# Layer entry with the small parts of the token tiles on VectorE, turned tile 3 in front of the first weight unit, and the constants loaded behind tile 1

### Which function is being tuned?

```python
def reference(x, ...):
    for l in range(DEPTH):                       # DEPTH = 2
        x = x + mixer_block(rmsnorm(x, norm_mix[l]), w_in[l], ...)   # proj = h @ w_in, heads, @ w_out
        x = x + hier_moe(rmsnorm(x, norm_ffn[l]), ...)               # 32 experts, top 2
    return rmsnorm(x, norm_final)

def rmsnorm(x, g):
    return x * lax.rsqrt(jnp.mean(x * x, axis=-1, keepdims=True) + EPS) * g
```

### Which lines change?

The loads are issued as tile 0, tile 1, constants, gains, tile 2, tile 3. GpSimd no longer subtracts; VectorE does so for all four tiles. Both engines get a new order, a different one for each layer. In layer 0 all four tiles are normalised before the first turned tile is taken out; in both layers the first weight unit is rounded by ScalarE between two tiles, and VectorE takes out turned tile 3 ahead of its last subtractions.

```diff
@@ SyncE
-            for t in range(NT):
+            def load_x(t):
                 sp.dma_start(x[:, t, :], x_in[0, t * P:(t + 1) * P, :]).then_inc(x_loaded[t], 16)
+            load_x(0)
+            load_x(1)
             sp.dma_start(cst[:, :], const[:, 0:N_CONST]).then_inc(const_loaded, 16)
             for l in range(DEPTH):
                 sp.dma_start(par_all[:, l, 0:4 * KD], gains[l, :, :]).then_inc(gains_loaded, 16)
+            load_x(2)
+            load_x(3)
@@ GpSimd
-            def rest_of_x(l, t):
-                pool.wait_ge(x_upper_ready, l * NT + t + 1)
-                passed(pool)
-                cols = slice(t * P, (t + 1) * P)
-                pool.tensor_tensor(x_rest_r[:, :, cols], x_rest[:, :, cols], trn_r[:, :, cols].bitcast(F32),
-                                   ALU.subtract).then_inc(x_split, 1)
-            for t in range(NT - 1):
-                rest_of_x(0, t)
...
-                if l:
-                    for t in range(NT - 1):
-                        rest_of_x(l, t)
@@ ScalarE
-                for t in range(NT):
-                    x_rms(l, t)
-                    if t == 2:
-                        if l == 0:
-                            act.wait_ge(gains_loaded, 16 * DEPTH)
-                        x_tile(l, 0)
-                for t in range(1, NT - 1):
-                    x_tile(l, t)
-                upper_part(l, 0)
-                x_tile(l, NT - 1)
+                x_rms(l, 0)
+                x_rms(l, 1)
+                if l == 0:
+                    x_rms(l, 2)
+                    x_rms(l, 3)
+                    act.wait_ge(gains_loaded, 16 * DEPTH)
+                    x_tile(l, 0)
+                    x_tile(l, 1)
+                    upper_part(l, 0)
+                else:
+                    x_square(l, 2)
+                    upper_part(l, 0)
+                    rsqrt(l, 1 + 2, 1, at=2)
+                    x_tile(l, 0)
+                    x_rms(l, 3)
+                    x_tile(l, 1)
+                x_tile(l, 2)
+                x_tile(l, 3)
@@ VectorE
-                for t in range(NT):
+                def x_turned(t):
+                    turned(l, "h", "g_mix", t, out=x_rest)
+                for t in range(NT - 1):
                     root_of_x(l, t)
                     normalise(t)
-                    if l == 0 and t == 1:
-                        v.wait_ge(gains_loaded, 16 * DEPTH)
-                    if t:
-                        turned(l, "h", "g_mix", t - 1, out=x_rest)
-                rest_of_weights(l, 0)
-                turned(l, "h", "g_mix", NT - 1, out=x_rest)
-                rest_of_x(l, NT - 1)
+                    if l and t == 1:
+                        x_turned(0)
+                if l == 0:
+                    root_of_x(l, 3)
+                    normalise(3)
+                    v.wait_ge(gains_loaded, 16 * DEPTH)
+                    x_turned(0)
+                    x_turned(1)
+                    rest_of_x(l, 0)
+                    x_turned(2)
+                    rest_of_x(l, 1)
+                    rest_of_weights(l, 0)
+                    x_turned(3)
+                else:
+                    x_turned(1)
+                    mean_of_x(l, 3)
+                    rest_of_x(l, 0)
+                    inverse_root(l, 1 + 3, 1, at=3)
+                    normalise(3)
+                    x_turned(2)
+                    rest_of_x(l, 1)
+                    x_turned(3)
+                    rest_of_weights(l, 0)
+                rest_of_x(l, 2)
+                rest_of_x(l, 3)
```

More of the change, by code:

```diff
@@ L874, in down_out, with x_square @@
                 act.wait_ge(E.y_ready, CREDIT + n + 1)
-            def x_rms(l, t):
+            def x_square(l, t):
                 act.wait_ge(x_loaded[t], 16)
@@ L880, in x_rms @@
                 act.activation(nat[:, t, :], x[:, t, :], ACT.Square, accum_out=st[:, 2, t:t + 1]).then_inc(squared, 1)
+            def x_rms(l, t):
+                x_square(l, t)
                 rsqrt(l, 1 + t, 1, at=t)
@@ L1977, in summed, with mean_of_x @@
                 ins.then_inc(combined, 1)
-            def root_of_x(l, t):
+            def mean_of_x(l, t):
                 if t == 0:
@@ L1986, in root_of_x @@
                     summed(l, t + 1)
+            def root_of_x(l, t):
+                mean_of_x(l, t)
                 inverse_root(l, 1 + t, 1, at=t)
```

### What does the profiler show before the change?

The page is one execution under the profiler, slowest core; times in us unless marked ns, Lnnn a source line. Parts: engine busy times, 40 slices in busy tenths (PEclk is TensorE's granted clock), DMA queues, the critical chain, the costliest instruction groups (busy, mean ns, idle before and its releaser), DMA issues.

```text
span 1744.0 us, 25375 instructions
## 1 busy us (share of the span) xinstructions
PE 1579.2 (91%) x10238; PEld 1107.4 (63%) x10238; DVE 746.3 (43%) x1492; ACT 385.1 (22%) x855; POOL 177.2 (10%) x129
## 2 busy tenths in 40 slices
PE   5999989999999988888789999889999999889885
PEld 4886967775666645645468778668755666545552
DVE  4434576345433323323453454762553333233224
ACT  5232445420000000000242325553100000000012
POOL 2000050010000000000210003301100000000001
PEclk8999989989999999999989999889899999999998
DMA  7991100378999999999833111021799999999995
GB/s 265 198 237 50 49 1 4 142 289 331 421 421 421 420 421 421 421 421 421 344 126 104 45 49 49 1 106 66 286 422 421 421 420 421 421 421 420 422 419 213
DMA packets 97008, 477.34 MB, mean 274 GB/s; under 512 B 12194, under 2 KB 32674, under 8 KB 47744
## 3 DMA queue, kind: packets, MB, share of 16 engines
q1 hardware_dynamic: 86736, 447.13, 63.1%
q0 software_dynamic: 10160, 28.58, 6.3%
HBM read 453.40 MB, written 30.15 MB: 277 GB/s over the span
## 4 chain that ended last, share of the span: by engine, by line
PE 60%; SPq 14%; DMA 11%; DVE 8%; ACT 4%; issue 2%; POOL 0%; POOLq 0%; DVEq 0%; ACTq 0%
PE bank L1151 21%; SPq L605 14%; PE bank L1309 13%; PE bank L1332 7%; DMA ring<-w_up 6%; PE bank L1297 5%; PE bank L1207 2%; DVE ring_r L1566 2%; DMA trn<-w_down 2%; DMA region_qk<-w_down 2%; PE bank L1275 2%; PE bank L1250 1%; PE bank L1193 1%; PE bank L1452 1%; DVE work L1566 1%
## 5 line engine op out<-in xcount | busy, mean ns | idle before, releaser
L1309 PE MATMUL bank<-ring,work 128*64 128x256 f32 x3456 | 394.6, 381 | 35.7 <-DMA ring<-w_up 16.9
L1309 PEld LDWEIGHTS bank<-ring,work 128*64 128x64 f32 x3456 | 245.0, 137 | 176.6 <-issue 32.5
L1151 PE MATMUL bank<-ring_r,trn_r 128*128 128x384 f32 (+3 forms) x768 | 207.7, 354 | 9.3 <-DVE ring_r L1566 5.0
L1949 DVE COPY work<-bank 128x256 f32<-128x256 f32 x64 | 27.2, 425 | 440.6 <-PE bank L1318 440.6
L1151 PE MATMUL bank<-ring_r 128*128 128x512 f32 (+3 forms) x512 | 184.6, 361 | 0.0
L1151 PE MATMUL bank<-trn_r,ring_r 128*128 128x512 f32 x512 | 171.2, 407 | 11.6 <-DVE ring_r L1566 11.5
L1151 PEld LDWEIGHTS bank<-ring_r,trn_r 128*128 128x128 f32 x768 | 140.4, 193 | 21.5 <-issue 6.4
L1566 DVE TENSOR_TENSOR ring_r<-ring,ring_r 128x1024 fp32r<-128x1024 f32 (+3 forms) x64 | 70.0, 1106 | 140.2 <-ACT ring_r L823 140.1
L1297 PE MATMUL bank<-work_r,nat_r 128*128 128x256 f32 x512 | 123.5, 283 | 0.0
L1151 PEld LDWEIGHTS bank<-trn_r,ring_r 128*128 128x128 f32 x512 | 97.5, 190 | 37.6 <-DVE ring_r L1566 14.4
L1935 DVE RECIPROCAL work<-work 128x256 f32<-128x256 f32 x64 | 112.2, 1753 | 2.2
(11 more groups left out here) (219 smaller groups left out, 2040.6 us busy)
## 6 DMA issues: line engine op xcount, KB each, us to landing
ring<-w_up SPq DMA_DIRECT2D x64, 2048.0 KB, 32.7
ring<-w_gate SPq DMA_DIRECT2D x44, 2048.0 KB, 31.4
region_qk<-w_down SPq DMA_DIRECT2D x22, 2048.0 KB, 32.9
ring<-w_down SPq DMA_DIRECT2D x22, 2048.0 KB, 32.8
v_log<-w_gate SPq DMA_DIRECT2D x20, 2048.0 KB, 32.9
trn<-w_down SPq DMA_DIRECT2D x20, 2048.0 KB, 33.6
ybuf<-zeros POOLq DMA_DIRECT2D x2, 4096.0 KB, 30.7
ring<-w_out SPq DMA_DIRECT2D x4, 2048.0 KB, 7.8
```

What stands on the lines that cost most here:

```text
L1151: ins = pe.matmul(dst, lhs, rhs, start=start and n == 0, stop=stop and n == 2)
L1309: ins = pe.matmul(dst[half * CAP:(half + 1) * CAP, 0:256], xt[:, k, column:column + CAP], w[:, h, j, half * 256:(half + 1) * 256], start=k ...
L1949: v.tensor_copy(hidt, bank[5][:, 0:256]).then_inc(E.hidt_ready, 1)
```

### How fast was the old version?

| | before |
|---|---|
| time, median of 3 (lowest to highest) | 1742.15 us (1736.24 to 1746.12) |
| the profiled execution: time, span | 1745.83 us, 1744.0 us |
| granted TensorE clock, mean | 0.964 |
| busy PE / DVE / ACT / POOL | 1579.2 / 746.3 / 385.1 / 177.2 us |
| first projection matmul (L1151), layer 0 | 28.10 us |
| first projection matmul (L1151), layer 1 | 888.25 us |

### Did it help?

Change in run time: -0.43%.

| | before | after |
|---|---|---|
| median of 12 runs each (lowest to highest) | 1742.64 us (1736.24 to 1746.93) | 1736.42 us (1731.25 to 1740.26) |
| ratio, with its 95% interval | | 0.9957 (0.9945 to 0.9969) |
| the profiled execution: time, span | 1745.83, 1744.0 us | 1734.89, 1733.1 us |
| busy POOL | 177.2 us | 162.1 us |
| first projection matmul, layer 0 | 28.10 us | 23.99 us |

The two medians differ by 6.2 us. By the ratio of the runs the change takes 7.5 us off 1742.64 (1742.64 x 0.0043; 5.4 to 9.6 by the interval), which is under 0.5%. In the profiled executions the layer 0 entry gives 3.06 us (78.74 - 75.68) and the layer 1 entry, from the first sum to the 192 matmuls, 4.63 us (74.56 - 69.93), together 7.7 us. The whole spans differ by 10.9 us. The other 3.2 us lie outside the two entries and are smaller than the scatter shown at the end of the experiments.

What follows compares the result with a forecast made beforehand. At both layer entries TensorE waits for the last token tile and first weight unit to be split. Gains of 2.8 us (layer 0) and 1.9 (layer 1) sum to 4.7, from 1742.15 to about 1737.5 us, range 1731 to 1744.

Steps and rivals of the forecast that it cites:

- GpSimd's subtractions stretch VectorE's of the first weight unit: Layer 0 entry: VectorE's rest of the first weight unit took 2.76 us while GpSimd subtracted, against 1.23 with GpSimd idle.
- turned tile 3 stands behind that subtraction: Layer entries: turned tile 3 queued behind VectorE's first weight unit, leaving ScalarE idle 2.40 us in layer 0.
- layer 0 gains 2.8 us at the first matmul: Layer 0 entry: ScalarE done at 24.1, VectorE's last subtraction at 25.3 instead of 28.10, about 2.8 us earlier.
- the landing of tile 3: Layer 0 loads: issue at about 3.6 us plus a latency like the constants' 8.1 us, landing near 11.5 us.
- The work behind it: Layer 0, after tile 3 lands: normalised and turned by about 15.4, then 8.6 us of ScalarE work, to 24.1.
- layer 1 gains 1.9 us: Layer 1 entry: ScalarE's wait of about 2.4 us goes, about 0.5 us is given back, about 1.9 us earlier.
- a denser VectorE queue: Layer 1 entry: VectorE's queue, now denser, gives back about 0.5 us of the gain.
- The rival told of in the prediction: Layer 0: tile 3 about 5 us later, first matmul 2.2 us late; if layer 1 gains nothing, about 1744 us.
- how much of an entry's gain reaches the end: Behind both entries: the chain runs mostly through TensorE, then expert loads, so a gain should reach the end nearly whole.

### Why was the prediction right in its direction and half of its reasons, and small in its sizes?

Both entries became shorter, by 7.7 us together in the traces, and the ratio of the times, 7.5 us (5.4 to 9.6), agrees with that. The main cause is that ScalarE, with VectorE feeding it, waits less on the way to the first projection matmul, which starts 4.1 us earlier in layer 0 (28.10 to 23.99) and 3.1 us earlier in layer 1, counted from the first sum of the returned tiles. TensorE's clock then took about 1.05 us of the gain in layer 0 away and added 1.5 in layer 1. The forecast was 4.7 us in all. That its 1737.5 us lies within 1.1 us of the measured median is partly luck: the entries gave 3.0 us more than it had summed, and in layer 0 two misses, 1.3 us too little at the first matmul and the 1.05 us lost behind it, nearly cancelled (2.8 us forecast, 3.06 measured).

- Said: GpSimd's subtractions stretch VectorE's of the first weight unit from 1.23 to 2.76 us, and this goes away. It held. With only the subtractions moved to VectorE, in the old order, the first matmul came 1.7 and 1.5 us earlier, about the 1.53 us of the stretching. VectorE was not slowed but held up until GpSimd had nearly finished (GpSimd ended at 24.02 us, VectorE's own 1.23 us ran from 23.87). With the subtractions put back on GpSimd in the new order, 0.6 us (0.9 with a late load taken in) and 1.3 us were given back.
- Said: turned tile 3 stands behind that subtraction and ScalarE waits 2.4 us for it. It held: the wait is gone in both layers. The new order, with GpSimd still subtracting, gave 3.2 us in layer 0 and 1.8 in layer 1.
- Not named as a saving: in layer 0 the order gave more than that wait. Before, the root of tile 2 stood in VectorE's queue behind turned tile 0, whose transposes waited for the constants until 10.68 us, and ScalarE waited 3.27 us. Now the square and root of tile 3, 1.7 us, run in that time and no longer between ScalarE's copies. With only the subtractions moved this wait was still there (3.29 us). With the loads in the old order and the new order of work the constants came just as late (10.58 us) and the first matmul was not delayed.
- Said: layer 0 gains 2.8 us at the first matmul. It gained 4.11. The term that was off is the landing of tile 3, put at 11.5 us from the constants' 8.1 us from issue to landing, although the loads of the token tiles themselves took 5.3 us in the kernel before:

```profile
x<-x_in SPq DMA_DIRECT2D x4, 512.0 KB, 5.3
```

  Its square started at 9.97 without waiting for its load. The work behind it was sized well: from there to the end of ScalarE's last copy 12.6 us were reckoned (11.5 to 24.1), and 12.7 us measured (9.97 to 22.68).
- Missed in layer 0: the first projection matmuls run at half pace, and for longer than before, 5.5 us (until 29.5) instead of 3.2 (until 31.3). So of the 4.11 us only 3.06 were left at the start of the 192 matmuls that follow the first eight column tiles. Four matmuls put into the gap ahead of the projection, their results never read, showed that this is the pace and no other wait: from the first projection matmul to the 192 it took 49.17 us instead of 51.69.
- Said: layer 1 gains 1.9 us, 2.4 of ScalarE's wait less 0.5 given back by a denser VectorE queue. It gained 3.11. Nothing was given back, though VectorE's busy time in the stretch rose from 14.5 us to 15.6. ScalarE's idle time fell by 3.0 us: the wait of 2.41 us went, and one of 0.70 us for the root of tile 2 as well, which the rounding of the first weight unit now fills.
- Missed in layer 1: the filler matmuls, which keep TensorE running ahead of the projection and are never read, now end 0.58 us before it instead of 3.04, and the granted clock is 1.00 at its start instead of 0.50. Worth 1.5 us: with the filler cut from 14 to 4 matmuls the kernel after lost 1.64 us behind an unmoved first matmul, and with it doubled to 28 the kernel before gained 1.49 the same way.
- The loads, which the change moved and to which the prediction gave no gain of their own, gained nothing: with them in the old order the first matmul came at 23.97 us.

The rival told of in the prediction, tile 3 landing 5 us late behind the moved loads, did not come about: in four traces with the moved loads ScalarE never waited for tile 3, and at most 1.02 us for tile 2.

What stays open is how the 7.5 us of the time divide. With the subtractions back on GpSimd the ratio to before was 0.9942, and with only the subtractions moved 0.9955, as low as the 0.9957 of the whole change. The stretches read in the traces give 5.1 and 3.3 us for these two against 7.7 for the whole. The intervals overlap, and two executions of nearly the same program differ by 12 us in one stretch alone. For the same reason the times do not show how much of an entry's gain reaches the end.

### What carries over to other kernels?

Where two engines work at the same time and an instruction of one is stretched, look at when it ends: if it is its usual length behind the other's end, it was blocked. Moving the other engine's work into idle time of the first cost nothing here. Then look at what stood behind the blocked instruction in its queue, and at any instruction that waits for a load ahead of work that could already run. Here the order was worth as much as the blocking or more (1.8 to 3.5 us against 0.6 to 1.7). Size a shortened wait in front of TensorE together with its clock: what is won up to the first matmul can be partly lost, or added to, by the pace of the next dozen. Parts of a few us are read in the trace, between instructions that both kernels have, since whole times scatter by more.

### What did the runs show of the hardware?

- GpSimd holds up even a tiny two-input instruction of VectorE. In layer 0 of the kernel before, one on a single column took 0.82 us, where the same took 0.16 with GpSimd idle, and it ended at 17.92, as GpSimd's subtraction did (15.58 + 2.33 = 17.91):

```profile
15.58 2.33 POOL L704 TENSOR_TENSOR ring_r<-ring,trn_r 128x1024 fp32r<-128x1024 f32 x1 [15.14 <-ACT trn_r L892]
...
17.10 0.82 DVE L1566 TENSOR_TENSOR st<-st 128x1 f32<-128x1 f32 x1 [0.57 <-ACT st L793]
```

- The idle gap alone does not settle the pace behind it. In layer 1 the granted clock was 0.50 at the first projection matmuls behind 3.04 us of idleness in the kernel before. With the short filler the first ones ran at full pace behind 2.64 us of idleness, and then the clock fell (0.57 on average from 880 to 884 us). With only the subtractions moved TensorE stood for 3.00 us, and with them back on GpSimd for 2.06 us, and both ran on at full pace.
- The granted clock in the records and the pace can disagree. In layer 0 of the kernel after this stretch shows 1.00:

```profile
24.00:29.50 5.50, 5.50 (x13) 4.33 (x14) 4.50 (x12) 1.52 (x2) 0.00 (x0) 1.00 1.02 338
```

  But it holds 13 matmuls in 5.5 us, 0.42 us each, where 14 take 3.2 us at the full clock in layer 1. The timeline of the same kernel shows the step:

```profile
28.42 0.63 PE L1156 MATMUL bank<-ring_r 128*128 128x512 f32 x1
28.85 0.89 PE L1156 MATMUL bank<-trn_r,ring_r 128*128 128x512 f32 x2
29.58 0.40 PE L1156 MATMUL bank<-ring_r 128*128 128x512 f32 x1
```

  The kernel with the old loads has the same durations there and a recorded 0.50 from 22 to 28 us. The Trainium skill, page "TensorE: Matmul & The Clock Gate", section "Seeing it yourself", warns that the trace's clock events on trn2 have been seen to be unreliable; this trace agrees, and the durations decide.
